# Latent attention steps over all eight heads, with 1,024-wide exponentials

### What does this kernel compute?

```python
def one_block(args):
    qn_b, qr_b, start = args
    s = (jnp.einsum('bqhd,bkhd->bhqk', qn_b, k_nope, preferred_element_type=jnp.float32)
         + jnp.einsum('bqhr,bkr->bhqk', qr_b, k_rope, preferred_element_type=jnp.float32)) * scale
    qpos = start + jnp.arange(BLOCK, dtype=jnp.int32)
    s = jnp.where(kpos[None, :] <= qpos[:, None], s, NEG_INF)
    pr = jax.nn.softmax(s, axis=-1)
    return jnp.einsum('bhqk,bkhd->bqhd', pr.astype(v.dtype), v)
```

### What was edited?

A step is now a key block with all eight heads. PSUM is declared as four tensors of two banks; the scores go to one of two pairs of banks (0, 1 and 2, 3), the output banks become 4 to 6, and query preparation and block ends have only bank 7. There is one exponential, and where needed one mask multiplication, of 128x1024 a step; pT has three buffers of 1,024 and olT one. LOOK is 1: the scores of step n stand ahead of the pT-times-V matmuls of step n-1.

```diff
-        pb = [top.enter_context(nc.psum_tensor("pb%d" % i, [128, 512], F32)) for i in range(8)]
+        pp = [top.enter_context(nc.psum_tensor("pp%d" % i, [128, 1024], F32)) for i in range(4)]
+        pb = [pp[i // 2][:, (i % 2) * 512:(i % 2 + 1) * 512] for i in range(8)]
...
-                pT = sb("pT", [128, 4, 512], BF16, mst)
+                pT = sb("pT", [128, 3, 1024], BF16, mst)
...
-                olT = sb("olT", [128, 2, D], BF16, mst)
+                olT = sb("olT", [128, 1, D], BF16, mst)
...
-                LOOK = 2
+                LOOK = 1
...
-                            mm(pb[6][:], wqn[:, c, h, :], cqT[:, c, cols], c == 0, c == 1, ["wqn"] + cq_keys, [PB(6)])
-                        cp("dve", qn_sb[:, hk2, :], pb[6][:], [PB(6)], [("qn_sb", hk2)])
+                            mm(pb[7][:], wqn[:, c, h, :], cqT[:, c, cols], c == 0, c == 1, ["wqn"] + cq_keys, [PB(7)])
+                        cp("dve", qn_sb[:, hk2, :], pb[7][:], [PB(7)], [("qn_sb", hk2)])
...
-                        mm(pb[6][:], wukT[:, h, :], qn_sb[:, hk2, :], True, True, ["wukT", ("qn_sb", hk2)], [PB(6)])
-                        cp("dve", qabs[:, qk, h, :], pb[6][:], [PB(6)], [("qabs", qk, h)])
+                        mm(pb[7][:], wukT[:, h, :], qn_sb[:, hk2, :], True, True, ["wukT", ("qn_sb", hk2)], [PB(7)])
+                        cp("dve", qabs[:, qk, h, :], pb[7][:], [PB(7)], [("qabs", qk, h)])
...
-                        for hg in range(2):
-                            steps.append((i, kb, hg))
+                        steps.append((i, kb))
...
-                    n0 = first_of_ig[ig - 1] + 4
+                    n0 = first_of_ig[ig - 1] + 2
                     for h in range(8):
                         for part in range(4):
-                            defer(n0 + 2 * (4 * h + part), (lambda ig=ig, h=h, part=part: qprep(ig, h, part)))
+                            defer(n0 + 4 * h + part, (lambda ig=ig, h=h, part=part: qprep(ig, h, part)))
...
-                    act(pT[:, pk, :], pb[sbk][:], AF.Exp, [PB(sbk)], [("pT", pk)], scale=float(MLA_SCALE))
+                    pr_ = n % 2
+                    pk = n % 3
+                    for half_ in range(2):
+                        for hg in range(2):
+                            hs_ = range(4 * hg, 4 * hg + 4)
+                            src_, key_ = ((qabs, "qabs"), (qrope, "qrope"))[half_]
+                            mm(pb[2 * pr_ + hg].rearrange("p (h q) -> p h q", h=4), KT[:, half_, kcol], src_[:, qk, 4 * hg:4 * hg + 4, qc],
+                               half_ == 0, half_ == 1, [("KT", kb)] + [(key_, qk, h) for h in hs_], [PB(2 * pr_ + hg)])
+                    act(pT[:, pk, :], pp[pr_][:], AF.Exp, [PB(2 * pr_), PB(2 * pr_ + 1)], [("pT", pk)], scale=float(MLA_SCALE))
...
-                        tt("dve", pv, pv, cst[:, 1 + m, :].unsqueeze(1).to_broadcast([128, 4, 128]), ALU.mult,
+                        pv = pT[:, pk, :].rearrange("p (h q) -> p h q", h=8)
+                        tt("dve", pv, pv, cst[:, 1 + m, :].unsqueeze(1).to_broadcast([128, 8, 128]), ALU.mult,
...
-                        defer(n + 3, lambda i=i: evac_b(i))
-                        defer(n + 5, lambda i=i: evac_c(i, 0))
-                        defer(n + 7, lambda i=i: evac_c(i, 1))
+                        defer(n + 2, lambda i=i: evac_b(i))
+                        defer(n + 3, lambda i=i: evac_c(i, 0))
+                        defer(n + 4, lambda i=i: evac_c(i, 1))
```

More of the change, by code:

```diff
@@ L502, in evac_a @@
                         nh = 3 if bk < 2 else 2
-                        ov = pb[3 + bk][:, 0:nh * 129].rearrange("p (h f) -> p h f", f=129)
-                        rcp(rc[:, 3 * bk:3 * bk + nh], ov[:, :, 128], [PB(3 + bk)], ["rc"])
+                        ov = pb[4 + bk][:, 0:nh * 129].rearrange("p (h f) -> p h f", f=129)
+                        rcp(rc[:, 3 * bk:3 * bk + nh], ov[:, :, 128], [PB(4 + bk)], ["rc"])
                         tt("dve", olat[:, ok, 384 * bk:384 * bk + nh * 128].rearrange("p (h f) -> p h f", f=128),
                            ov[:, :, 0:128], rc[:, 3 * bk:3 * bk + nh].unsqueeze(2).to_broadcast([128, nh, 128]),
-                           ALU.mult, [PB(3 + bk), "rc"], [("olat", ok)])
+                           ALU.mult, [PB(4 + bk), "rc"], [("olat", ok)])
                 def evac_b(i):
                     ok = i % 2
-                    tp = pb[6][:].bitcast(BF16)
+                    tp = pb[7][:].bitcast(BF16)
                     for h in range(8):
-                        tr(tp[:, h * 128:(h + 1) * 128], olat[:, ok, h * 128:(h + 1) * 128], [("olat", ok)], [PB(6)])
-                    cp("dve", olT[:, ok, :], tp[:, :], [PB(6)], [("olT", ok)])
+                        tr(tp[:, h * 128:(h + 1) * 128], olat[:, ok, h * 128:(h + 1) * 128], [("olat", ok)], [PB(7)])
+                    cp("dve", olT[:, 0, :], tp[:, :], [PB(7)], [("olT", 0)])
                 def evac_c(i, part):
@@ L518, in evac_c @@
                     for h in range(4 * part, 4 * part + 4):
-                        mm(pb[7][:, (h % 4) * 128:(h % 4 + 1) * 128], olT[:, ok, h * 128:(h + 1) * 128], wuv[:, h, :],
-                           True, True, [("olT", ok), "wuv"], [PB(7)])
+                        mm(pb[7][:, (h % 4) * 128:(h % 4 + 1) * 128], olT[:, 0, h * 128:(h + 1) * 128], wuv[:, h, :],
+                           True, True, [("olT", 0), "wuv"], [PB(7)])
                     cp("dve", o_b[:, i, 512 * part:512 * (part + 1)], pb[7][:], [PB(7)], [("o_b", i)])
@@ L537, in build_program @@
                 first_of_ig = {}
-                for n, (i, kb, hg) in enumerate(steps):
-                    if kb == 0 and hg == 0 and i % 4 == 0:
+                for n, (i, kb) in enumerate(steps):
+                    if kb == 0 and i % 4 == 0:
                         first_of_ig[i // 4] = n
                 for ig in range(1, 4):
-                    n0 = first_of_ig[ig - 1] + 4
+                    n0 = first_of_ig[ig - 1] + 2
                     for h in range(8):
                         for part in range(4):
-                            defer(n0 + 2 * (4 * h + part), (lambda ig=ig, h=h, part=part: qprep(ig, h, part)))
+                            defer(n0 + 4 * h + part, (lambda ig=ig, h=h, part=part: qprep(ig, h, part)))
                 def s_stage(n):
-                    i, kb, hg = steps[n]
+                    i, kb = steps[n]
                     qk = (i // 4) % 2
@@ L551, in s_stage @@
                     kcol = slice(kb * 128, (kb + 1) * 128)
[L552 to L559, removed]
@@ L561, in s_stage @@
+                    act(pT[:, pk, :], pp[pr_][:], AF.Exp, [PB(2 * pr_), PB(2 * pr_ + 1)], [("pT", pk)], scale=float(MLA_SCALE))
                     if kb >= 4 * i:
                         m = kb - 4 * i
-                        pv = pT[:, pk, :].rearrange("p (h q) -> p h q", h=4)
-                        tt("dve", pv, pv, cst[:, 1 + m, :].unsqueeze(1).to_broadcast([128, 4, 128]), ALU.mult,
+                        pv = pT[:, pk, :].rearrange("p (h q) -> p h q", h=8)
+                        tt("dve", pv, pv, cst[:, 1 + m, :].unsqueeze(1).to_broadcast([128, 8, 128]), ALU.mult,
@@ L565, in s_stage @@
                            [("pT", pk), "consts"], [("pT", pk)])
                 def p_stage(n):
-                    i, kb, hg = steps[n]
+                    i, kb = steps[n]
                     nkb = 4 * i + 4
[L570 to L573, removed]
+                    pk = n % 3
+                    for h in range(8):
+                        ob = 4 + h // 3
                         oc = (h % 3) * 129
-                        mm(pb[ob][:, oc:oc + 129], pT[:, pk, hh * 128:(hh + 1) * 128], Vg[:, kb, :],
+                        mm(pb[ob][:, oc:oc + 129], pT[:, pk, h * 128:(h + 1) * 128], Vg[:, kb, :],
@@ L576, in p_stage @@
                            kb == 0 and h % 3 == 0, kb == nkb - 1, [("pT", pk), ("Vg", kb)], [PB(ob)], skip=True)
-                    if kb == nkb - 1 and hg == 1:
+                    if kb == nkb - 1:
                         evac_a(i)
-                        defer(n + 3, lambda i=i: evac_b(i))
-                        defer(n + 5, lambda i=i: evac_c(i, 0))
-                        defer(n + 7, lambda i=i: evac_c(i, 1))
+                        defer(n + 2, lambda i=i: evac_b(i))
+                        defer(n + 3, lambda i=i: evac_c(i, 0))
+                        defer(n + 4, lambda i=i: evac_c(i, 1))
```

### What does the profiler show before the change?

The page is one execution under the profiler, slowest core; times in us unless marked ns, Lnnn a source line. Parts: engine busy times, 40 slices in busy tenths (PEclk is TensorE's granted clock), DMA queues, the critical chain, the costliest instruction groups (busy, mean ns, idle before and its releaser), DMA issues. The chain is left out here.

```text
span 2541.2 us, 50532 instructions; the slowest of 8 cores (2518.9 to 2541.2 us)
## 1 busy us (share of the span) xinstructions
PE 2101.1 (83%) x15141; PEld 1178.5 (46%) x15296; DVE 1137.4 (45%) x2505; ACT 1221.5 (48%) x2271; POOL 252.7 (10%) x313
## 2 busy tenths in 40 slices
PE   1566589999999999966886999996658859999966
PEld 1455255555666666633443444443234434444432
DVE  0444465224111100114675566664536755666645
ACT  1456256877888888852444322222424442222224
POOL 2322211001000000000001000000100010000001
PEclk8667799999999999987997999998979979999988
DMA  8776500000000000015222444444222224554431
GB/s 93 104 111 103 100 1 10 2 2 2 2 2 2 2 1 2 2 28 95 49 40 37 72 72 72 71 72 76 74 53 51 40 46 64 75 74 72 72 75 67
DMA packets 116856, 126.11 MB, mean 50 GB/s; under 512 B 25328, under 2 KB 96240, under 8 KB 116592
## 3 DMA queue, kind: packets, MB, share of 16 engines
q0 software_dynamic: 96368, 97.48, 26.2%
q1 hardware_dynamic: 20224, 25.40, 3.5%
HBM read 211.94 MB, written 8.39 MB: 87 GB/s over the span
## 5 line engine op out<-in xcount | busy, mean ns | idle before, releaser
L202 ACT ACTIVATE pT<-pb 128x512 bf16<-128x512 f32 x1088 | 647.5, 597 | 161.6 <-PE pb L191 107.1
L191 PE MATMUL pb<-wei,hnT 128*128 128x512 bf16 x2004 | 482.2, 381 | 2.7 <-issue 0.5
L191 PEld LDWEIGHTS pb<-Vg,pT 128*128 128x128 bf16 x4352 | 329.4, 98 | 296.0 <-issue 69.8
L191 PE MATMUL pb<-Vg,pT 128*128 128x129 bf16 x4352 | 430.1, 221 | 19.2 <-DVE olat L205 12.6
L191 PE MATMUL pb<-qrope,KT 128*128 128x512 bf16 x1088 | 413.1, 380 | 1.9 <-POOL qrope L205 1.8
L191 PE MATMUL pb<-qabs,KT 128*128 128x512 bf16 x1088 | 413.3, 380 | 0.4
L202 ACT ACTIVATE sg<-pb 128x256 f32<-128x256 f32 x256 | 97.9, 383 | 516.0 <-PE pb L194 502.0
L205 DVE TENSOR_TENSOR hres<-pb,hres 128x512 f32<-128x512 f32 x512 | 326.9, 680 | 0.0
L191 PEld LDWEIGHTS pb<-wei,hnT 128*128 128x128 bf16 x2048 | 201.1, 98 | 243.9 <-issue 5.3
L205 DVE TENSOR_TENSOR pT<-pT,cst 128x512 bf16<-128x512 bf16 x128 | 57.3, 449 | 509.5 <-ACT pT L202 509.0
L191 PE MATMUL pb<-weo,acT 128*128 128x512 bf16 x996 | 258.8, 379 | 1.5
(11 more groups left out here) (216 smaller groups left out, 2189.8 us busy)
## 6 DMA issues: line engine op xcount, KB each, us to landing
wei<-w_ei POOLq DMA_DIRECT2D x32, 1024.0 KB, 9.5
xb<-xT_full POOLq DMA_DIRECT2D x16, 1024.0 KB, 10.6
weo<-w_eo POOLq DMA_DIRECT2D x32, 512.0 KB, 7.4
hres<-x_own SPq DMA_DIRECT2D x16, 512.0 KB, 4.4
xpb<-xT_pair POOLq DMA_DIRECT2D x16, 512.0 KB, 6.1
xb<-xT_q POOLq DMA_DIRECT2D x4, 1024.0 KB, 8.4
wG<-w_in POOLq DMA_DIRECT2D x8, 512.0 KB, 24.5
wpg<-w_pg POOLq DMA_DIRECT2D x2, 2048.0 KB, 16.4
```

The source lines that it names most:

```text
L191: S.op("pe", lambda e: e.matmul(out, lhsT, rhs, start=start, stop=stop, skip_group_check=skip), r, w)
L202: S.op("act", lambda e: e.activation(out, in_, func, scale=scale, **kw), r, w)
```

### How long did it take before?

| what | before |
|---|---|
| median of three runs | 2545.68 us |
| profiled execution, span of the slowest core | 2541.2 us |
| TensorE busy | 2101.1 us (83%) |
| ScalarE busy | 1221.5 us (48%) |
| VectorE busy | 1137.4 us (45%) |
| exponentials of the latent attention | 647.5 us, 1088 of 597 ns |
| first and last of them start at | 309.2 and 1117.6 us |

### What was expected?

TensorE was taken to bound attention at 1.32 us a key block. First query preparation +27, masks +20, wide exponential +4, block ends -5 and bank 7 collisions +4 made +50 us: 2594 us, range 2568 to 2622 us.

### Did it help?

The kernel now needs 4.2% more time.

The changed kernel takes 2646.61 us (median of 4 runs, 2643.98 to 2670.81) against 2544.99 us for the kernel before on the same chip: ratio 1.042, 95% interval 1.0367 to 1.0473. It is slower by 102 us, twice the +50 us that was forecast. (The ratio goes by the means, which one execution of 2670.81 us raises; by the medians it is 1.040.) Some executions of later runs were disturbed, with a lower granted clock on one half of the cores, so kernels are compared by the ratio of the undisturbed ones alone.

The account below looks back on a forecast made before the run.

Parts of the forecast that it names:

- TensorE bounds the stretch, and cheaper exponentials bring nothing: Attention steps: TensorE takes 1.32 us a key block against 1.19 us of exponentials, so the 480 unmasked steps don't wait for ScalarE.
- The wide exponential just fits, 0 to 15 us: Unmasked steps, LOOK = 1: exponential fits behind 1.32 us less delays, or misses by tens of ns; +4 us in the sum.
- Masks, +20 us: Masked steps: scores, exponential, 0.8 us mask and pT matmuls form a 3.5 us chain shared by two steps, 1.73 us each.
- the +0.4 us a step: Masked steps: 1.73 us against 1.32, for some 48 of 64 masked steps without query preparation as filler.
- First query preparation, +27 us: Ahead of the steps: in one bank each of 32 parts waits for the previous read, 1.67 us against 0.75 to 0.84.
- Block ends, -5 us: Ends of query blocks: hidden behind 0.86 us of scores instead of 0.43, saving about 5 us.
- their collision with query preparation in bank 7, +4 us: Steps with query preparation: block ends and preparation share the single bank 7, costing about 4 us.

### Why was the prediction wrong, and where it was right?

**Main cause of the measured outcome.** The kernel became 102 us slower (2544.99 to 2646.61 us, ratio 1.042), above all because the 128x1024 exponential, 1.02 us, is read by matmuls that stand only 1.31 us of TensorE work behind its scores, while exponential and handovers need 1.49 us. A plain key block takes 1.41 us instead of 1.32, and a masked one more. Putting one more group of pT-times-V matmuls in between (LOOK = 2), with nothing else changed back, brought the kernel to about 2588 us and shortened the steps by 56 us; two exponentials of 512 columns instead, with LOOK = 1 kept, brought it to about 2612 us and shortened the steps by 37 us. The second cause is the single bank in the first query preparation: with two banks there alone the kernel took 2614.01 us and the steps started 27.6 us earlier. With both cures (LOOK = 2, and two banks in the first preparation) it stood at 1.0072 of the time before, about 2562 us.

**TensorE bounds the stretch, and cheaper exponentials bring nothing: right.** ScalarE's work fell by 91 us, and with both causes removed the kernel is still no faster than before; plain key blocks take 1.319 us against 1.320.

**"The wide exponential just fits, 0 to 15 us" (+4 us in the sum): the step that failed.** The rule was right (it must fit behind one step of other TensorE work less the delays on both sides), but the delays were given no number. They are 0.16 us for the last matmul to end after the next could be issued, 0.16 us to ScalarE and 0.15 us back, 0.47 us together. With 1.02 us of exponential that is 1.49 against 1.31 us: it misses by 0.18 us, and not by some tens of ns. Shared by two steps the chain is 1.40 us a step; measured are 1.41 against 1.32. Over the 424 key blocks of the nine query blocks without query preparation this is 38 us, and these blocks took 630 us instead of 584 (one core). The other seven, where the matmuls of query preparation can stand in as cover, took 243.5 us instead of 223.4, and still 237.0 with LOOK = 2.

All of it could have been read in the trace of before:

```profile
913.53 0.38 PE L191 MATMUL pb<-qabs,KT 128*128 128x512 bf16 x1
...
913.75 0.38 PE L191 MATMUL pb<-qrope,KT 128*128 128x512 bf16 x1
...
914.28 0.60 ACT L202 ACTIVATE pT<-pb 128x512 bf16<-128x512 f32 x1
```

A matmul of 512 columns shows 0.38 us where the next starts 0.22 us later, and the exponential starts 0.15 us after its scores have ended (914.13 to 914.28), as 1031 of the 1088 do. In the first query preparation a matmul started 0.15 us after VectorE's read had ended (289.30 to 289.45), and ScalarE's 128x1024 copies out of PSUM took 1.00 us. The sum is 1.46 us, over the 1.32 us of cover. The Trainium skill, page "TensorE: Matmul & The Clock Gate", section "Single matmul latency", gives (398 + N)/2.4 ns for one matmul at 2.4 GHz, which makes 379 ns for 512 columns; the rows have 0.38 us too, but as the profile models a matmul's end, they are no independent test of it.

**Masks, +20 us: right mechanism, too large.** The chain shared by two steps is there: masked steps come 2.11 and 1.49 us apart, 1.80 us a step where 1.73 were forecast. But the kernel before already had stalls there (1.58 us for some key blocks instead of 1.32), which the +0.4 us a step did not take off. The mask of 1,024 took 0.69 us and not 0.8. Twelve steps around a block end went from 18.6 to 20.5 us; 1.1 us of these 1.9 are the plain step's 0.09, so the masks and the block end add about 0.8 us a query block, some 13 us if all 16 are alike.

**First query preparation, +27 us: right mechanism, and the number in part by luck.** The forecast was 1.67 us a part in one bank against 0.84 in two. Measured were 1.92 and 0.88 us a part: the 1.67 us came from a part of two matmuls of 0.59 us together, and in the changed kernel these take 1.01 us, because the granted clock is 0.50 there: 2.09 us for the part, the 0.42 us more. So the stretch from the preparation's first matmul to the first exponential grew by 33 us (33.9 to 67.2, means of 8 cores), and putting the second bank back took 30.5 of them away. The first exponential came only 29 us later because that first matmul happened to start 4 us earlier in this execution (267.7 us instead of 271.8). Both kernels wait in this stretch for one load: VectorE idles 6.30 us before and 5.10 us after until it has landed.

**Block ends, -5 us, and their collision with query preparation in bank 7, +4 us: the second was too small, as far as the traces tell.** With both cures the query blocks without query preparation took 4 us less than before and those with it 12 us more, and over the first nine query blocks TensorE waited 23.2 us for query preparation, against 8.2 us before. No run changed bank 7 alone in the steps, so both numbers are readings and not tests.

**What stays open.** 17 of the 544 exponentials start 0.43 us and not 0.15 us after the end of their scores (one at 903.77 us, where 903.49 would have been 0.15 us after), and the pattern needs a step to recover. 17 times 0.28 us is 5 us, about what a key block of 1.41 us instead of the chain's 1.40 costs in all. Why they are late is not known: as many are late in the kernel before and with LOOK = 2, where it costs a plain stretch nothing. And the 7 us behind the steps were not explained; the four other runs stand 0 to 7 us above the kernel before in that stretch.

### What carries over to other kernels?

Before a producer is made longer, or a pipeline one step shorter, add up the way from the last matmul issued to the first one that reads the result, with the end of the matmul and both handovers (0.47 us here besides the instruction), and hold it against the TensorE work that stands between in program order. Here it missed by 0.18 us in a chain that two steps share, and a plain step lost half of that, 0.09 us. Ask also what granted clock a row was read at before it is multiplied: the same part took 1.67 us in one kernel and 2.09 in the other. A cut of instruction counts on an engine with slack was worth nothing here (91 us of ScalarE's work), and the lag and the banks that it took were what kept TensorE fed.

### What did the runs show of the hardware?

ScalarE's cost is 0.83 ns a column and 0.17 us an instruction (597 and 1023 ns for 512 and 1,024 columns out of PSUM). The read across two banks shows no cost of its own: instructions of 2,048 and 4,096 columns that read SBUF, 1909 and 3616 ns, have the same 0.83 ns a column. The Trainium skill, page "ScalarE: Activation LUTs", section "Step-by-step: what each stage is for", has 0.833 ns per element whatever the function; the two sizes agree ((1023 - 597) / 512 = 0.832 ns). TensorE waits about as short as the tail of a matmul (0.16 us) hardly showed as waits of the matmuls: 134 us stood as "issue" of the weight loads in 500 us and 2.2 us as waits of the matmuls for ScalarE, where the weight loads had 33.8 us before and 19.1 us with LOOK = 2. And a one-bank sequence of matmul, read, matmul ran at a granted clock of 0.50 (1.2 GHz) from 280 to 340 us, with pairs of matmuls of 1.01 us instead of 0.59; with two banks the mean from 280 to 310 us was 0.73.
